# The end of a hybrid DiT block: all eight result tiles added to the residual by accumulating stores, and the last expert's rows closed behind the sixth tile

## The chip, the cores and the metric

The kernel runs on one core of one Trainium2 chip. The metric is the device time of one execution in microseconds (us). Three runs of the kernel before gave 1340.86, 1341.91 and 1342.51 us; the median is 1341.91 us. An execution taken by the profiler is the source of every row below.

## The reference, cut to what matters

One layer of a diffusion backbone on 1024 latent tokens of 1024 features. A token mixer gives a first residual sum `x`; then an expert-choice mixture of 16 experts runs on it, each expert on the 128 tokens that it chose, and its output is normed, scaled and added to `x`:

```python
def rms_norm(x, g):
    xf = x.astype(jnp.float32)
    y = xf * lax.rsqrt(jnp.mean(xf * xf, axis=-1, keepdims=True) + EPS)
    return (y * g.astype(jnp.float32)).astype(x.dtype)
...
    ye = jnp.einsum("becf,efd->becd", hid, w_down) * gate[..., None].astype(h.dtype)
    return jnp.zeros_like(h).at[bidx, idx].add(ye)
...
        y_lat = ec_moe(h_lat, router_w[l], exp_w_gate[l], exp_w_up[l], exp_w_down[l])
        x = x + mod_lat[5] * rms_norm(y_lat, norm_g[l, 3])
```

The change concerns the last line alone: norm the summed expert outputs, scale them, add the residual, store.

## The kernel before, in words

The tokens lie in eight tiles of 128 rows by 1024 float32 (one token a partition, 512 KB a tile). Earlier in the program GpSimd has stored the first residual sum, `x2`, into the result `out` in HBM, tile by tile; `x2` also stays in the on-chip memory.

The experts run one after the other on TensorE, which is in front of everything until it ends. The output of experts 0 to 13 is added row by row into `y_dram` in HBM by indirect accumulating stores. The last two experts (LE = 2, EL = 14) aren't stored there: their 128 rows each are closed by hand ("row 0" and "row 1" below). For that GpSimd fetches, for the tokens of expert 14 and of expert 15, the rows of `x2` out of `out` (`x2r`) and the rows of `y_dram` (`yr`).

The end then goes like this, each engine in its own written order, held together by semaphores:

- **SyncE (SP)** loads the eight tiles of `y_dram` into `yt` (L1078).
- **ScalarE (ACT)** takes for each tile the mean square and its root (`tile_root`, L1364 and L1366), and for rows 0 and 1 the same (`row_root`). Its order is tiles 0 to 3, row 0, tiles 4 to 7, row 1 (`RANK`).
- **VectorE (DVE)** takes the reciprocal of the root (L1549) and multiplies the tile by it and by the scaled gain `row5` (L1550); both together are `scaled`. Tiles 0 to 4 (`N_ACC = 5`) end there. For tiles 5 to 7 VectorE also adds `x2` (L1595). Between tile 4 and tile 5 it closes row 1's sum, as soon as TensorE's last expert is there (L1585, L1591). At the end `row_done` scales row 0 and row 1 and adds `x2r` (L1572). Each finished tile and row raises the semaphore `fin`.
- **GpSimd (POOL)** waits for `fin` and stores tiles 0 to 4 into `out` with an accumulating DMA (L1628): the DMA adds the tile to the `x2` that lies there. When all five accumulating stores and the three plain ones have landed (semaphores `out`, `out_full`), it overwrites the tokens of row 0 in `out` by an indirect store, waits for that, and then those of row 1 (L1657).
- **SP** stores tiles 5 to 7, whose sum is complete, with plain DMAs (L1083), and waits for all stores.

The two indirect stores come after all eight tiles, since they replace rows inside them; row 1 comes after row 0, since a token can be in both.

Of the kernel before, what the change touches and what calls it, by code (L numbers as in the profile page):

```python
# [8 lines left out]
ALU = mybir.AluOpType  # L9
# [6 lines left out]
def hybrid_block(nc, x, c, ctx, c_ctx, ada_w, ada_b, norm_g, w_in, conv_w, conv_b, dn_A_log, dn_dt_bias,  # L16
# [7 lines left out]
    NL, NC = T // P, TC // P  # L24
# [39 lines left out]
    with ExitStack() as es:  # L64
# [5 lines left out]
        def sem(name):  # L70
            if name not in sems:
                sems[name] = es.enter_context(nc.semaphore(name))
            return sems[name]
# [911 lines left out]
        assert NL * D == 2 * KD * F and EL % 2 == 0  # L985
        x2r, yr = (xs[EL % NX - 2], xs[EL % NX - 1]), (xs[EL % NX], xs[EL % NX + 1])
        assert NX == 4 and EL % NX == 2
        N_ACC = 5
        RANK = [0, 1, 2, 3, NL] + list(range(4, NL)) + [NL + 1]

        wo_k = w_out.rearrange("a (k p) n -> (a p) k n", p=P)
# [21 lines left out]
        def sp_tail(sp_):  # L1013

            for d in range(2):
                sp_.wait_ge(sem("s_kg"), turn(d, LAST))
                sp_.wait_ge(sem(f"st_o{d}"), 16 * (NL // 2 + 1))

            def load_xr(t):
                if t >= 2:  # L1020
                    sp_.wait_ge(sem("x2"), t - 1)
                sp_.dma_start(xr[t % 2], x_t[ORD[t]]).then_inc(sem(f"xr_in{t % 2}"), 16)

            def load(t):
                s = t % 2
                o = ORD[t]
                if t >= 2:
                    sp_.wait_ge(sem("fbT"), t - 1)
                    sp_.wait_ge(sem("mixz"), t - 1)
                for dst, src in ((fb[s], scan_dram[0, o]), (bb[s], scan_dram[1, o]), (zb_[s], z_dram[o]),  # L1030
                                 (zt_[s], zt_dram[:, :, cols(o)].rearrange("h e t -> e h t"))):
                    sp_.dma_start(dst, src).then_inc(sem(f"m_in{s}"), 16)
            load(0)
            load_xr(0)
            scan_store(sp_, steps[-2])
            scan_over(sp_)
            for h in range(2):
                sp_.dma_start(wo[:, :, h * 512:(h + 1) * 512], wo_k[:, :, h * 512:(h + 1) * 512])\
                    .then_inc(sem(f"wo_in{h}"), 16)
                if h == 0:  # L1040
                    load(1)
            scan_store(sp_, steps[-1])
            load_xr(1)
            scan_stored(sp_)
            for t in range(2, NL):
                load(t)
                load_xr(t)

            sp_.wait_ge(sem("h2ps"), NL)
            sp_.wait_ge(sem("mps"), NL)  # L1050
            for i in range(2):
                sp_.wait_ge(sem(f"h2_out{i}"), 16 * NL // 2)

            def load_in(e):
                s = e % 2
                for j, src in enumerate((wg_e, wu_e)):
                    if e >= 2:
                        sp_.wait_ge(sem("gu"), 2 * (e - 2) + j + 1)
                    sp_.dma_start(ew[s][j], src[e]).then_inc(sem(f"gu_in{s}"), 16)

            def load_down(e):
                if e >= 2:
                    sp_.wait_ge(sem("down"), e - 1)
                sp_.dma_start(ew[e % 2][2], wd_e[e]).then_inc(sem(f"d_in{e % 2}"), 16)


            load_in(0)
            for e in range(E_N):
                if e == 0:
                    sp_.wait_ge(sem("logit"), NL)  # L1070
                    sp_.wait_ge(sem("y_zero"), 32 * NL)
                if e + 1 < E_N:
                    load_in(e + 1)
                load_down(e)
            sp_.wait_ge(sem("y_sc"), 16 * EL)
            sp_.wait_ge(sem("gu"), 2 * EL + 2)
            for t in range(NL):
                sp_.dma_start(yt[:, t, :], y_t[t]).then_inc(sem(f"tile_in{t // 2}"), 16)  # L1078
            for i in range(LE):
                sp_.wait_ge(sem(f"xs_in{i}"), 16 * (E_N // NX + 1))  # L1080
            for t in range(N_ACC, NL):
                sp_.wait_ge(sem("fin"), t + 1)
                sp_.dma_start(out_t[t], yt[:, t, :]).then_inc(sem("out_full"), 16)  # L1083
            sp_.wait_ge(sem("out"), 16 * N_ACC)
            sp_.wait_ge(sem("out_full"), 16 * (NL - N_ACC))
            sp_.wait_ge(sem("out_rows"), 16 * LE)

        def pe_tail(pe):
# [314 lines left out]
        def dve_tail(dve, link):  # L1403
            v = nc.vector
# [142 lines left out]
            def scaled(i, src):  # L1547
                dve.wait_ge(sem("ysq"), 2 * RANK.index(i) + 2)
                link(v.reciprocal(rstd[:, i:i + 1], rstd[:, i:i + 1]))  # L1549
                return v.scalar_tensor_tensor(src, src, rstd[:, i:i + 1], row5, ALU.mult, ALU.mult)  # L1550
# [25 lines left out]
            dve.wait_ge(sem("ye"), EL + 1)  # L1576
            dve.wait_ge(sem(f"xs_in{EL % NX}"), 16 * (E_N // NX + 1))
            v.tensor_tensor(yr[0], yr[0], ye[EL % 2], ALU.add).then_inc(sem("rows"), 1)
            for t in range(2, N_ACC):
                scaled(t, yt[:, t, :]).then_inc(sem("fin"), 1)  # L1580
            dve.wait_ge(sem("down"), E_N)
            dve.wait_ge(sem(f"xs_in{EL % NX + 1}"), 16 * (E_N // NX + 1))
# [7 lines left out]
                hs_ = slice(h * 512, (h + 1) * 512)  # L1590
                ins = v.tensor_tensor(yr[1][:, hs_], yr[1][:, hs_], ps[4 + h][:], ALU.add)  # L1591
            ins.then_inc(sem("rows"), 1)
            for t in range(N_ACC, NL):
                link(scaled(t, yt[:, t, :]))
                v.tensor_tensor(yt[:, t, :], yt[:, t, :], x2[:, t, :], ALU.add).then_inc(sem("fin"), 1)  # L1595
            for i in range(LE):
                row_done(i)

        def pool_tail(pool):
            p = nc.gpsimd  # L1600
            scan_over(pool)
            for t in range(NL):
                if t == NL - 1:
                    pool.wait_ge(sem("h2"), NL)
                    p.tensor_tensor(h2[t % 2], h2[t % 2], rowv[:, 2, :], ALU.add).then_inc(sem("h2"), 1)
                pool.wait_ge(sem("h2"), t + 1 if t < NL - 1 else NL + 1)
                pool.dma_start(h2_t[ORD[t]], h2[t % 2]).then_inc(sem(f"h2_out{t % 2}"), 16)
                pool.dma_start(out_t[ORD[t]], x2[:, ORD[t], :]).then_inc(sem("x2_out"), 16)
            pool.wait_ge(sem("route"), 5)
            for i in range(2):  # L1610
                pool.wait_ge(sem(f"h2_out{i}"), 16 * NL // 2)
            pool.wait_ge(sem("y_zero"), 32 * NL)

            def gather(e):
                p.indirect_dma_start(xs[e % NX], None, h2_dram,
                                     bass.IndirectOffsetOnAxis(ap=idxT[:, e:e + 1], axis=0))\
                    .then_inc(sem(f"xs_in{e % NX}"), 16)
            for e in range(NX):
                gather(e)
            def rows_in(dst, src, e, k):  # L1620

                pool.wait_ge(sem("xsps"), 2 * (E_N - NX + k + 1))
                p.indirect_dma_start(dst, None, src, bass.IndirectOffsetOnAxis(ap=idxT[:, e:e + 1], axis=0))\
                    .then_inc(sem(f"xs_in{k}"), 16)

            def added(t):
                pool.wait_ge(sem("fin"), t + 1)
                pool.dma_start(out_t[t], yt[:, t, :], accum_op=ALU.add).then_inc(sem("out"), 16)  # L1628

            for e in range(EL):  # L1630
                if 1 <= e <= E_N - NX:
                    pool.wait_ge(sem("xsps"), 2 * e)
                    gather(e + NX - 1)
                if e == EL - 1:
                    pool.wait_ge(sem("x2_out"), 16 * NL)
                    for i in range(LE):
                        rows_in(x2r[i], out_rows, EL + i, EL % NX - 2 + i)

                pool.wait_ge(sem("ye"), e + 1)
                if e >= 1:  # L1640
                    pool.wait_ge(sem("y_sc"), 16 * e)
                p.indirect_dma_start(y_dram, bass.IndirectOffsetOnAxis(ap=idxT[:, e:e + 1], axis=0), ye[e % 2], None,  # L1642
                                     compute_op=ALU.add).then_inc(sem("y_sc"), 16)
            pool.wait_ge(sem("y_sc"), 16 * EL)
            for i in range(LE):
                rows_in(yr[i], y_dram, EL + i, EL % NX + i)
            for i in range(LE):
                pool.wait_ge(sem(f"xs_in{i}"), 16 * (E_N // NX + 1))
            for t in range(N_ACC):
                added(t)  # L1650
            pool.wait_ge(sem("out"), 16 * N_ACC)
            pool.wait_ge(sem("out_full"), 16 * (NL - N_ACC))
            for i in range(LE):
                pool.wait_ge(sem("fin"), NL + i + 1)
                if i > 0:
                    pool.wait_ge(sem("out_rows"), 16 * i)
                p.indirect_dma_start(out_rows, bass.IndirectOffsetOnAxis(ap=idxT[:, EL + i:EL + i + 1], axis=0), yr[i], None)\  # L1657
                    .then_inc(sem("out_rows"), 16)
# [862 lines left out]
```

## Time and profile before

| | |
|---|---|
| median of three runs | 1341.91 us (1340.86 to 1342.51) |
| the profiled execution's own time | 1342.35 us |
| its span, first to last instruction | 1340.6 us |
| lies around the span | 1.75 us |
| TensorE matmul busy | 1228.4 us, 92% of the span |
| VectorE, ScalarE, GpSimd busy | 57%, 32%, 17% |
| last matmul of the program ends | at 1313.85 us of the span |

The table says that TensorE fills nearly the whole span, but not its last 27 us: behind 1313.85 there is no matmul at all. The change is in that end, so the rows below come from the last 40 us, by their time from the span's start.

### The profile page before, as it was taken

What the parts mean: (1) busy time and instruction counts of PE and PEld (TensorE: products, weight loads), DVE (VectorE), ACT (ScalarE), POOL (GpSimd) and SP (SyncE); (2) the same over time, 40 slices, a digit from 0 to 9 for tenths busy, and PEclk for the clock granted to TensorE, in tenths of its full rate; (3) what the DMA queues carried; (4) which work ended last, traced back from release to release, by engine and by line L of the source; (5) the groups of instructions that cost most, each with busy time, mean ns of one, the idle gap of its engine ahead of it and who ended that gap; (6) DMA issues with size and microseconds to landing.
All of it is one profiled execution on the core that took longest, in us unless ns stands there. A gap on an engine that the chain in (4) does not pass through costs nothing.

```text
span 1340.6 us, 14739 instructions
## 1 busy us (share of the span) xinstructions
PE 1228.4 (92%) x5500; PEld 711.8 (53%) x5500; DVE 768.7 (57%) x1113; ACT 429.4 (32%) x1109; POOL 226.2 (17%) x205
## 2 busy tenths in 40 slices
PE   4999999999998999899999989981799999999992
PEld 3555555555544555588999744440444444444440
DVE  5299889887926778579898656647300101010116
ACT  5333232313111112567887545531101011010123
POOL 0300000020000021165677100001100101010112
PEclk9999999999998999999999999995799999999996
DMA  9923455442142443376766755526599999999967
GB/s 366 287 79 102 124 162 150 142 146 94 48 128 77 90 94 85 80 205 199 223 211 207 265 203 188 188 79 227 199 346 339 332 341 324 349 320 353 319 221 184
DMA packets 206164, 270.69 MB, mean 202 GB/s; under 512 B 73685, under 2 KB 122830, under 8 KB 206094
## 3 DMA queue, kind: packets, MB, share of 16 engines
q1 hardware_dynamic: 186182, 212.54, 48.2%
q0 software_dynamic: 13840, 50.86, 12.4%
q10 hardware_dynamic: 6072, 6.35, 1.4%
q8 instruction: 44, 0.72, 0.2%
q14 instruction: 26, 0.21, 0.1%
HBM read 217.75 MB, written 51.97 MB: 201 GB/s over the span
## 4 chain that ended last, share of the span: by engine, by line
PE 73%; DVE 13%; DMA 8%; SPq 2%; ACT 2%; issue 1%; POOLq 0%; DVEq 0%; ACTq 0%
PE ps L2045 18%; PE ps L1210 17%; PE ps L1233 8%; PE ps L1165 7%; PE ps L448 4%; PE ps L429 4%; DVE arena L2412 3%; DMA tok_dram<-arena 2%; DVE arena L2483 2%; DVE arena L2481 2%; DMA arena<-w_in 2%; DMA arena<-ada_w 1%; PE ps L522 1%; PE ps L1944 1%; PE ps L495 1%
## 5 line engine op out<-in xcount | busy, mean ns | idle before, releaser
L2045 PE MATMUL ps<-arena 128*128 128x512 f32 (+1 forms) x1072 | 424.9, 554 | 5.3 <-DMA arena<-w_in 5.3
L2045 PEld LDWEIGHTS ps<-arena 128*128 128x128 f32 x1072 | 201.6, 191 | 205.9 <-issue 195.4
L1210 PE MATMUL ps<-arena 128*128 128x512 f32 x512 | 226.8, 596 | 1.4 <-ACT arena L1359 1.4
L2412 DVE SCALAR_TENSOR_TENSOR arena<-arena,taps 128x1024 f32<-128x1024 f32 x160 | 207.5, 1297 | 5.5
L1210 PEld LDWEIGHTS ps<-arena 128*128 128x128 f32 x512 | 96.5, 191 | 116.6 <-issue 114.8
L1560 DVE TENSOR_TENSOR arena<-arena,ps 128x512 f32<-128x512 f32 x16 | 11.0, 688 | 223.3 <-PE ps L1210 223.3
L1165 PE MATMUL ps<-arena 128*128 128x512 f32 x256 | 115.5, 597 | 2.9 <-DMA arena<-w_out 2.9
L1233 PE MATMUL ps<-arena 128*128 128x512 f32 x256 | 112.5, 592 | 0.0
L448 PE MATMUL ps<-arena 128*128 128x128 f32 (+5 forms) x632 | 69.6, 253 | 7.6 <-DVE arena L658 3.9
L1233 PEld LDWEIGHTS ps<-arena 128*128 128x128 f32 x256 | 47.5, 190 | 54.0 <-issue 54.0
L1165 PEld LDWEIGHTS ps<-arena 128*128 128x128 f32 x256 | 46.5, 190 | 53.4 <-issue 49.5
L1377 ACT ACTIVATE arena<-ps 128x512 f32<-128x512 f32 x16 | 9.6, 598 | 198.7 <-PE ps L1210 198.7
L1642 POOL DMA_INDIRECT y_dram<-arena x14 | 22.3, 1594 | 289.5 <-DVE arena L1567 289.5
L448 PEld LDWEIGHTS ps<-arena 128*128 128x128 f32 (+4 forms) x632 | 62.4, 168 | 15.3 <-issue 8.7
L2227 ACT ACTIVATE arena<-arena,vcols 128x1280 f32<-128x1280 f32 (+1 forms) x20 | 25.9, 1297 | 137.0 <-DVE arena L2412 136.8
L1359 ACT ACTIVATE arena<-ps 128x512 f32<-128x512 f32 x32 | 19.0, 594 | 143.4 <-PE ps L1199 143.4
L1566 DVE TENSOR_SCALAR arena<-ps,arena 128x512 f32<-128x512 f32 x14 | 10.5, 750 | 91.7 <-PE ps L1233 91.7
L429 PE MATMUL ps<-arena 128*128 128x128 f32 x448 | 62.4, 282 | 0.2 <-DVE arena L669 0.2
L2428 DVE SCALAR_TENSOR_TENSOR arena<-arena,silu_c 128x256 f32<-128x256 f32 x112 | 57.0, 509 | 4.0
L1850 POOL DMA_DIRECT2D arena<-ada_w x16 | 14.4, 902 | 259.3 <-DVE arena L2428 217.9
L429 PEld LDWEIGHTS ps<-arena 128*128 128x128 f32 x448 | 55.3, 191 | 3.5 <-issue 1.5
L633 DVE TENSOR_TENSOR arena<-arena,neg_mask 128x512 f32<-128x512 f32 (+1 forms) x36 | 47.4, 1318 | 2.8 <-DMA arena<-g_dram 2.7
(336 smaller groups left out, 1579.2 us busy)
## 6 DMA issues: line engine op xcount, KB each, us to landing
arena<-exp_w_gate SPq DMA_DIRECT2D x16, 2048.0 KB, 11.1
arena<-exp_w_up SPq DMA_DIRECT2D x16, 2048.0 KB, 9.5
arena<-exp_w_down SPq DMA_DIRECT2D x16, 2048.0 KB, 10.8
arena<-ada_w POOLq DMA_DIRECT2D x16, 1024.0 KB, 6.4
arena<-w_in SPq DMA_DIRECT2D x28, 512.0 KB, 4.8
arena<-ada_w SPq DMA_DIRECT2D x4, 2048.0 KB, 19.6
arena<-x SPq DMA_DIRECT2D x16, 512.0 KB, 6.4
arena<-g_dram SPq DMA_DIRECT2D x16, 512.0 KB, 5.7
```

The source lines that it names most:

```text
L429: last = mm(out[:, h * P:(h + 1) * P], lhsT[:, h, :], rhs[:, h, :], start=True, stop=True)
L448: last = mm(heads(bA[d][:])[rows, h, cc], lhsT[k, h, rows], rhs[k, h, cc], start=True, stop=True)
L633: return nc.vector.tensor_tensor(out, out, bh(neg_mask[:, d, :], n), ALU.add)
L1165: last = mm(ps[2 + 2 * s + h][:], mixT[s][:, k, :], wo[:, k, h * 512:(h + 1) * 512], start=(k == 0), stop=(k == KD - 1))
L1210: last = mm(ps[gu_bank[s] + j][:], xsT[s][:, k, :], ew[s][j][:, k, :], start=(k == 0), stop=(k == KD - 1))
L1233: last = mm(ps[down_bank(e) + h][:], hidT[s][:, k, :], ew[s][2][:, k, h * 512:(h + 1) * 512], start=(k == 0), stop=(k == KF - 1))
L2045: last = mm(ps[3 * (m % 2) + gi][:, 0:w], wring[(m + 1) % NW][:, k, :], hT[:, k, o:o + w], start=(k == 0), stop=(k == KD - 1))
L2227: ins = a(dst, cacc[n_conv(mm) % 2][:, 0:w], ACT.Silu, bias=bcol)
L2412: ins = v.scalar_tensor_tensor(accg, cin_l[ci % 2][:, j // 3:j // 3 + GR, j % 3:j % 3 + GW], tp[:, j:j + 1], accg, ALU.mult, ALU.add)
L2428: ins = v.scalar_tensor_tensor(out, blk[:, k, :], silu_c[:, k, 0:1], out, ALU.mult, ALU.add)
L2481: link(v.tensor_tensor(tm, yo4[:, :, j, j + 1:BL].unsqueeze(3).to_broadcast([P, 3, n, j]), z4[:, :, j, 0:j].unsqueeze(2).to_broadcast([P, ...
L2483: link(v.tensor_tensor(z4[:, :, j + 1:BL, 0:j], z4[:, :, j + 1:BL, 0:j], tm, ALU.subtract))
```

## The change

All eight tiles now go through `scaled` alone and are stored by GpSimd's accumulating DMA; VectorE's additions of `x2` to tiles 5 to 7 are gone, and so are SP's three plain stores and the semaphore `out_full`. VectorE's `scaled` of tile 5 stands ahead of the closing of row 1's sum, no longer behind it.

```diff
-        N_ACC = 5
...
-            for t in range(N_ACC, NL):
-                sp_.wait_ge(sem("fin"), t + 1)
-                sp_.dma_start(out_t[t], yt[:, t, :]).then_inc(sem("out_full"), 16)
-            sp_.wait_ge(sem("out"), 16 * N_ACC)
-            sp_.wait_ge(sem("out_full"), 16 * (NL - N_ACC))
+            sp_.wait_ge(sem("out"), 16 * NL)
...
-            for t in range(2, N_ACC):
+            for t in range(2, 6):
                 scaled(t, yt[:, t, :]).then_inc(sem("fin"), 1)
...
             ins.then_inc(sem("rows"), 1)
-            for t in range(N_ACC, NL):
-                link(scaled(t, yt[:, t, :]))
-                v.tensor_tensor(yt[:, t, :], yt[:, t, :], x2[:, t, :], ALU.add).then_inc(sem("fin"), 1)
+            for t in range(6, NL):
+                scaled(t, yt[:, t, :]).then_inc(sem("fin"), 1)
...
-            for t in range(N_ACC):
+            for t in range(NL):
                 added(t)
-            pool.wait_ge(sem("out"), 16 * N_ACC)
-            pool.wait_ge(sem("out_full"), 16 * (NL - N_ACC))
+            pool.wait_ge(sem("out"), 16 * NL)
```

On VectorE, from tile 4's `scaled` to row 0's closing, the order was (the names in brackets are semaphores; `down` is TensorE's last expert, `ysq` ScalarE's root):

```order
L1549 RECIPROCAL rstd<-rstd 128x1 [waits ysq]
L1550 SCALAR_TENSOR_TENSOR arena<-arena,rstd 128x1024 [waits dve_chain]
L1585 SCALAR_TENSOR_TENSOR arena<-ps,arena 128x512 [waits xs_in3,down]
L1585 SCALAR_TENSOR_TENSOR arena<-ps,arena 128x512
L1591 TENSOR_TENSOR arena<-arena,ps 128x512 [waits affps,dve_chain]
L1591 TENSOR_TENSOR arena<-arena,ps 128x512
L1549 RECIPROCAL rstd<-rstd 128x1 [waits ysq]
L1550 SCALAR_TENSOR_TENSOR arena<-arena,rstd 128x1024 [waits dve_chain]
L1595 TENSOR_TENSOR arena<-arena 128x1024 [waits dve_chain]
```

and is now (tile 4, tile 5, row 1's sum, tile 6; the line numbers are those of the changed file, five lower here):

```order
L1544 RECIPROCAL rstd<-rstd 128x1 [waits ysq]
L1545 SCALAR_TENSOR_TENSOR arena<-arena,rstd 128x1024 [waits dve_chain]
L1544 RECIPROCAL rstd<-rstd 128x1 [waits ysq]
L1545 SCALAR_TENSOR_TENSOR arena<-arena,rstd 128x1024 [waits dve_chain]
L1580 SCALAR_TENSOR_TENSOR arena<-ps,arena 128x512 [waits xs_in3,down]
L1580 SCALAR_TENSOR_TENSOR arena<-ps,arena 128x512
L1586 TENSOR_TENSOR arena<-arena,ps 128x512 [waits affps,dve_chain]
L1586 TENSOR_TENSOR arena<-arena,ps 128x512
L1544 RECIPROCAL rstd<-rstd 128x1 [waits ysq]
L1545 SCALAR_TENSOR_TENSOR arena<-arena,rstd 128x1024 [waits dve_chain]
```

Tile 5's pair has moved ahead of row 1's sum, and the addition behind each of the last three pairs is gone.

On GpSimd's queue, from the fetching of the rows to the end, there stood:

```order
L1623 DMA arena<-y_dram,arena 128x1024 [waits xsps,y_sc]
L1623 DMA arena<-y_dram,arena 128x1024 [waits xsps]
L1628 DMA out<-arena 128x1024 [waits fin,xs_in1,xs_in0]
L1628 DMA out<-arena 128x1024 [waits fin] x4
L1657 DMA out<-arena 1024x1024 [waits fin,out_full,out]
L1657 DMA out<-arena 1024x1024 [waits out_rows,fin]
```

and now stands:

```order
L1617 DMA arena<-y_dram,arena 128x1024 [waits xsps,y_sc]
L1617 DMA arena<-y_dram,arena 128x1024 [waits xsps]
L1622 DMA out<-arena 128x1024 [waits fin,xs_in1,xs_in0]
L1622 DMA out<-arena 128x1024 [waits fin] x7
L1650 DMA out<-arena 1024x1024 [waits fin,out]
L1650 DMA out<-arena 1024x1024 [waits out_rows,fin]
```

Eight accumulating stores in a row instead of five, and the first indirect store waits for these eight alone.

## Rows read from the trace of the kernel before

**Rows 1.** The page, the chain of waits that ended last: shares by engine.
```profile
PE 73%; DVE 13%; DMA 8%; SPq 2%; ACT 2%; issue 1%; POOLq 0%; DVEq 0%; ACTq 0%
```

**Rows 2.** The end of that chain in order of time: start us, us, what.
```profile
1323.96 1.24 DVE arena L1595
...
1325.21 3.80 DMA out<-arena
...
1329.04 0.78 issue
1329.82 3.94 DMA out<-arena
...
1333.80 0.53 issue
```

**Rows 3.** Timeline of VectorE from tile 4 on: start us, us, instruction.
```profile
1313.30 1.28 DVE L1550 SCALAR_TENSOR_TENSOR arena<-arena,rstd 128x1024 f32<-128x1024 f32 x1
1314.50 1.41 DVE L1585 SCALAR_TENSOR_TENSOR arena<-ps,arena 128x512 f32<-128x512 f32 x2
...
1317.15 0.15 DVE L1549 RECIPROCAL rstd<-rstd 128x1 f32<-128x1 f32 x1
1317.34 1.28 DVE L1550 SCALAR_TENSOR_TENSOR arena<-arena,rstd 128x1024 f32<-128x1024 f32 x1
1318.65 1.22 DVE L1595 TENSOR_TENSOR arena<-arena 128x1024 f32<-128x1024 f32 x1
...
1329.26 1.23 DVE L1572 TENSOR_TENSOR arena<-arena 128x1024 f32<-128x1024 f32 x1
```

**Rows 4.** Timeline of ScalarE: tile 5's root.
```profile
1314.14 0.29 ACT L1366 ACTIVATE rstd<-ssq,eps 128x1 f32<-128x1 f32 x1
```

**Rows 5.** Timeline of GpSimd: the issue of tile 4's accumulating store.
```profile
1314.88 0.85 POOL L1628 DMA_DIRECT2D out<-arena  x1 [1.82 <-DVE arena L1550]
```

**Rows 6.** L1628 in five windows, the accumulating stores: issue in ns, start, landing.
```profile
L1628 POOL DMA_DIRECT2D out<-arena x1: 998/998/998, 1307.2 to 1307.2; - x1
...
DMA to landing us min/median/max: 6.6/6.6/6.6
...
L1628 POOL DMA_DIRECT2D out<-arena x2: 883/940/998, 1307.2 to 1308.3; - x2
...
DMA to landing us min/median/max: 6.6/8.0/9.5
...
L1628 POOL DMA_DIRECT2D out<-arena x1: 853/853/853, 1310.8 to 1310.8; - x1
...
DMA to landing us min/median/max: 9.4/9.4/9.4
...
L1628 POOL DMA_DIRECT2D out<-arena x1: 853/853/853, 1312.2 to 1312.2; - x1
...
DMA to landing us min/median/max: 10.5/10.5/10.5
...
L1628 POOL DMA_DIRECT2D out<-arena x1: 853/853/853, 1314.9 to 1314.9; - x1
...
DMA to landing us min/median/max: 11.2/11.2/11.2
```

**Rows 7.** L1078, the last of the eight loads from y_dram: start and landing.
```profile
L1078 SPq DMA_DIRECT2D arena<-y_dram x1: 464/464/464, 1298.0 to 1298.0; - x1
...
DMA to landing us min/median/max: 12.9/12.9/12.9
```

**Rows 8.** Timeline of SP's queue: the three plain stores.
```profile
1319.96 5.58 SPq L1083 DMA_DIRECT2D out<-arena  x3
```

**Rows 9.** Busy time by stage (last three columns: TensorE's clock, DMA share, GB/s).
```profile
1304.00:1308.00 4.00, 4.00 (x10) 1.71 (x9) 2.81 (x5) 3.96 (x8) 0.79 (x1) 1.00 1.03 420
...
1316.00:1322.00 6.00, 0.00 (x0) 0.00 (x0) 5.86 (x8) 2.58 (x6) 0.00 (x0) 0.65 1.04 206
...
1326.00:1327.00 1.00, 0.00 (x0) 0.00 (x0) 0.96 (x2) 0.00 (x0) 0.00 (x0) 0.50 1.00 401
```

## The prediction

> **What bounds the kernel now.** I read the page first, for the chain that ended last: TensorE has 73% of it [rows 1]. But the last matmul ends at 1313.85 us, and nothing in the diff stands ahead of the end, so I followed the chain from there. Its last pieces [rows 2] are what the change is about: VectorE adds `x2` to tile 7 until 1325.2; SP's plain store of that tile takes 3.80 us to land, at 1329.0; 0.78 us later GpSimd issues the indirect store of row 0, which lands 3.94 us after that; 0.53 us later comes the issue of row 1's store, and the end. So the path through the end is VectorE's queue, then one plain store, then two indirect stores in series. The reader should see that row 0's store starts when the *last of all eight* stores lands, whichever that is. The question is whether an accumulating store of tile 7 lands before 1329.0.
>
> Then I looked at what the accumulating stores do now, since VectorE hides them. Their starts and times to landing [rows 6] give landings at 1307.2 + 6.6 = 1313.8, 1308.3 + 9.5 = 1317.8, 1310.8 + 9.4 = 1320.2, 1312.2 + 10.5 = 1322.7 and 1314.9 + 11.2 = 1326.1. Each is issued within 1.4 to 2.7 us of the one before, but they land one behind the other and the time to landing grows: they queue. The windows tell at what rate [rows 9]. From 1316 to 1322 no other transfer can be moving: the last load from `y_dram` landed at 1298.0 + 12.9 = 1310.9 [rows 7], and the first plain store was only issued at 1319.96 [rows 8]. In that stretch the DMA engines are full (share 1.04) and move 206 GB/s. With loads ahead of it they move 420, and with plain stores alone behind it 401, at the same full share. So an accumulating store occupies the DMA engines for about twice as long per byte as a plain one.
>
> **VectorE's part.** Removed: three additions of 1.22 us [rows 3]. A `scaled` alone repeats at 1.39 us: 0.19 from reciprocal to product (1317.15 to 1317.34) and 1.20 from product to the next instruction (1313.30 to 1314.50). With tile 5 ahead of row 1's sum, tile 5's reciprocal can start at 1314.50; its root is there at 1314.14 + 0.29 = 1314.43 [rows 4], so the added wait costs nothing. Its product runs from 1314.69 to 1315.97. Queued behind it is row 1's sum, which starts 1.39 us later than before (its two inputs from TensorE are there already, so nothing else moves): the reciprocal behind it goes from 1317.15 to 1318.54. Tile 6's product ends at 1318.73 + 1.28 = 1320.0, tile 7's 1.39 us later, at 1321.4. Then row 0 and row 1 take a `scaled` with an addition each, 0.19 + 1.31 (1317.34 to 1318.65) + 1.22 = 2.7 us, and the last addition ends near 1326.8, where it ended at 1329.26 + 1.23 = 1330.5 [rows 3]. Who waits for row 1's sum: ScalarE's last squaring and root, which VectorE wants only near 1324, over 5 us after that sum. All this is 3.7 us gained on VectorE. It gains nothing by itself, because both rows wait for the eight tiles.
>
> **GpSimd's and SP's part.** SP's three stores go; nothing was queued behind them on SP but the final waits. GpSimd gets three more issues of 0.85 us; it issued tile 4's store 0.30 us after the product (1314.58 to 1314.88) [rows 5], so the new ones go out near 1316.3, 1320.3 and 1321.7. Tile 7 is thus issued 3.5 us sooner than the plain store at 1325.2. Behind them on GpSimd's queue are only the two indirect stores, which wait for the landings anyway, so the issues are hidden under the transfers.
>
> **The transfers.** This is the term that decides. At 1322.7 tile 3 has landed, and tiles 4 to 7 are all issued (the last at 1321.7), so four tiles are queued and the engines are never empty. The price of one such tile, between bounds: the two undisturbed steps between landings are 2.4 us (1317.8 to 1320.2) and 2.5 us (1320.2 to 1322.7); 524,288 bytes at 206 GB/s give 2.55 us; over the three steps from the first landing, which include the stretch shared with the loads, it is (1322.7 - 1313.8) / 3 = 2.97 us. The last step to 1326.1 was 3.4 us, but plain stores shared it. The low bound, if the plain rate held, is 524,288 bytes at 401 GB/s = 1.3 us. I take 2.5 us, by the undisturbed steps, since the changed kernel has no other transfer there. Tile 7 then lands at 1322.7 + 4 x 2.5 = 1332.7, where the last plain store landed at 1329.0: **3.7 us later**. What follows (0.78 + 3.94 + 0.53 us and row 1's store) is unchanged and moves with it. The gain of VectorE is covered by this queue: row 0 is ready near 1324.1 and waits almost 9 us.
>
> A page of the Trainium skill would give another sum. "DMA: Bandwidth & Descriptors", section "Anatomy of one DMA — SWDGE (gpsimd) path", prices a DMA at about 2.0 us fixed plus bytes at 436 GB/s, with no surcharge for adding: an estimate by it is 1.2 us a tile in a full queue, tile 7 at 1327.5, and a gain of 1.5 us. "Collectives: The Full Stack", section "The bandwidth ceiling: the fold count and why AG ≠ RS ≠ AR", says that a transfer with an add runs at half the rate since it reads two sources; by it the three tiles cost double. The trace sides with the second (206 against 401 GB/s) [rows 9].
>
> **Sum.** The span goes from 1340.6 to 1344.3; its own time from 1342.35 to 1346.05. The median of the runs is 0.44 us below that execution, so I predict 1341.91 + 3.7 = **1345.6 us**, 0.28% slower. About 0.2% (2.7 us) is what a measurement of this kernel can tell from no change.
>
> **The rivals.**
> (a) The queue is slower than its undisturbed steps. For it: 2.97 us a tile over the whole row of stores, with one step of 4.0 us. Against it: that step lies where loads still ran. It gives 1322.7 + 4 x 2.97 = 1334.6, 5.6 us later: 1347.5 us.
> (b) The change does not lose: an accumulating store costs by its bytes and the half rate belonged to the neighbours. Then four tiles at 1.3 us land at 1327.9, 1.1 us sooner: 1340.8 us, within 0.2%. Against it: no neighbour moved from 1316 to 1322. The loss stays within 0.2% whenever tile 7 lands before 1331.7, a step of 2.25 us or less; the smallest seen is 2.4.
> (c) Faster: the queue holds nothing back at all by then, and tile 7 lands as a lone store does, 3.80 us after its issue: 1321.7 + 3.8 = 1325.5, 3.5 us sooner, 1338.4 us. It decides for faster only if tile 7 lands before 1326.3, that is, four tiles in 3.6 us after tile 3. For it: VectorE does deliver 3.5 us sooner. Against it: tile 4 alone landed at 1326.1.
> (d) VectorE becomes the bound by row 1 closed 1.4 us later: row 1 would have to be later than row 0's landing near 1337; it is ready near 1326.8. I give it no chance.
>
> **How the numbers follow.** Forecast (steps of 2.25 to 2.75 us, 1344.6 to 1346.6) 0.70; (a) 0.10, and steps between that and the forecast's are in it; (b) with everything within 0.2% 0.17; (c) 0.03. Slower is 0.70 + 0.10 = 0.80, same 0.17, faster 0.03. The range reaches up to (a), 1347.6, and down into the upper half of (b), 1343.4: it leaves out the fast part of (b), (c), and the far end of (a), together under 2 in 10.
>
> **What the changed profile would show.** Right: accumulating stores 5 to 7 issued near 1316.3, 1320.3 and 1321.7; landings in steps of 2.5 us; the DMA share at 1.0 and some 205 GB/s without a break from 1316 to about 1332; GpSimd's first indirect store released near 1332.7 by a landing, and VectorE idle from 1326.8. Wrong: a rate well above 206 GB/s after 1322, when nothing else runs; stores issued later than computed (a wait in GpSimd's issue); or a last landing near or before 1329.

## The result, and the profile after

In 15 runs each, the changed kernel took 1346.48 us and the kernel before 1342.51 us (medians): 1.003 times as long, 95% interval 1.0016 to 1.0043. The forecast was 1345.6 us, 1343.4 to 1347.6, and slower. The profiled execution has a span of 1343.0 us against 1340.6.

The end of the chain of waits in the changed kernel (start us, us, what), which answers to [rows 2]:

```profile
1319.72 1.30 DVE arena L1545
1321.02 0.28 issue
1321.31 10.92 DMA out<-arena
1332.23 0.27 issue
1332.50 3.37 DMA out<-arena
...
1335.91 0.53 issue
```

VectorE is done with tile 7 at 1321.0 and its store is issued at once, but takes 10.92 us to land, where the plain store took 3.80. That landing releases the first indirect store. The two pieces behind it are shorter than in [rows 2]: 0.27 us for 0.78, and 3.37 for 3.94.

GpSimd's and VectorE's timelines (start us, us, instruction), which answer to [rows 5] and [rows 3]:

```profile
1315.88 0.85 POOL L1622 DMA_DIRECT2D out<-arena  x1 [0.54 <-DVE arena L1545]
1319.91 0.85 POOL L1622 DMA_DIRECT2D out<-arena  x1 [3.18 <-DVE arena L1545]
1321.31 0.85 POOL L1622 DMA_DIRECT2D out<-arena  x1 [0.54 <-DVE arena L1545]
1332.50 1.02 POOL L1650 DMA_INDIRECT out<-arena  x1 [10.34 <-DMA out<-arena]
```

```profile
1325.09 1.23 DVE L1567 TENSOR_TENSOR arena<-arena 128x1024 f32<-128x1024 f32 x1
```

VectorE has nothing left at 1326.3, 6 us before the landing that releases row 0.

Landings of tile 1's, tile 3's and tile 7's stores, by windows of L1622, which answer to [rows 6]:

```profile
L1622 POOL DMA_DIRECT2D out<-arena x1: 883/883/883, 1307.9 to 1307.9; - x1
DMA to landing us min/median/max: 9.1/9.1/9.1
...
DMA to landing us min/median/max: 10.2/10.2/10.2
...
L1622 POOL DMA_DIRECT2D out<-arena x1: 853/853/853, 1321.3 to 1321.3; - x1
DMA to landing us min/median/max: 10.9/10.9/10.9
```

Tile 1 lands at 1307.9 + 9.1 = 1317.0, tile 3 (issued at 1311.8) at 1322.0, tile 7 at 1332.2: 2.5 us for each of the two tiles up to tile 3 and (1332.2 - 1322.0) / 4 = 2.55 for each of the last four. Busy time by stage (last columns: DMA share, GB/s), which answers to [rows 9]:

```profile
1316.00:1322.00 6.00, 0.00 (x0) 0.00 (x0) 5.86 (x10) 2.18 (x6) 2.28 (x3) 0.64 1.06 209
1322.00:1328.00 6.00, 0.00 (x0) 0.00 (x0) 4.21 (x5) 0.00 (x0) 0.16 (x1) 0.50 1.06 210
1328.00:1331.00 3.00, 0.00 (x0) 0.00 (x0) 0.00 (x0) 0.00 (x0) 0.00 (x0) 0.50 0.77 152
1331.00:1332.00 1.00, 0.00 (x0) 0.00 (x0) 0.00 (x0) 0.00 (x0) 0.00 (x0) 0.50 0.07 12
```

The rate is that of before and doesn't rise once nothing else runs. It doesn't hold to about 1332, as the prediction had it: from 1331 on hardly anything moves (share 0.07), and tile 7 lands at 1332.2 all the same. So the landing comes over a microsecond after nearly all of the data have moved.

### The profile page after: what moved, and what is told of

It reads as the page before. It is cut to its first block, busy times and chain, and to the rows that moved or that the text cites. A ratio compares the mean times of both kernels' runs of the same rounds, so it can differ in the third digit from the quotient of the medians.

```text
span 1343.0 us, 14736 instructions
## 1 busy us (share of the span) xinstructions
PE 1229.6 (92%) x5500; PEld 712.3 (53%) x5500; DVE 757.9 (56%) x1110; ACT 429.6 (32%) x1109; POOL 228.3 (17%) x208
## 4 chain that ended last, share of the span: by engine, by line
PE 74%; DVE 12%; DMA 7%; ACT 3%; SPq 2%; issue 1%; POOLq 0%; DVEq 0%; ACTq 0%
PE ps L2038 21%; PE ps L1205 16%; PE ps L1228 7%; PE ps L1160 7%; PE ps L448 4%; PE ps L429 4%; DVE arena L2405 2%; DVE arena L2476 2%; DVE arena L2474 2%; DMA arena<-w_in 2%; PE ps L1937 1%; DMA arena<-ada_w 1%; PE ps L522 1%; PE ps L495 1%; PE ps L532 1%
## 5 line engine op out<-in xcount | busy, mean ns | idle before, releaser
L2394 DVE TENSOR_SCALAR arena<-arena,taps 128x256 f32<-128x256 f32 x14 | 6.6, 473 | 72.2 <-ACT arena L2114 35.5
```

## The experiments

The total times of all kernels here, the one before among them, spread over 4 to 13 us from run to run, so each ratio in the table is to runs of before taken with it. The profiles show one place of it: GpSimd's first fetch out of `y_dram`, up to which all kernels are the same, starts between 1294.7 and 1300.5 us of the span. So each profile was also read from that fetch to the end of the span ("the end" below). Release is the time from tile 0's product on VectorE (start) to the event that released row 0's indirect store.

| kernel | the end, us | release, us | ratio of the runs to before (95%) |
|---|---|---|---|
| before | 45.65 | 23.7 | |
| before, repeated | 44.44 | 22.6 | 0.9996 (0.9978 to 1.0013) |
| changed | 48.27 | 27.3 | 1.003 (1.0016 to 1.0043) |
| changed, repeated | 47.48 | 26.7 | 1.001 (0.9991 to 1.0029) |
| e1_plain | 40.53 | 19.3 | 0.9978 (0.9962 to 0.9995) |
| e2_old_order | 47.12 | 26.3 | 1.0019 (1.0006 to 1.0031) |
| e3_order_only | 45.66 | 23.3 | 0.9999 (0.9984 to 1.0014) |
| e4_six | 45.53 | 24.0 | 1.0005 (0.9992 to 1.0018) |
| e5_four | 45.40 | 23.8 | 1.0013 (0.9997 to 1.0029) |
| e6_busy | 47.81 | 26.0 | 1.0039 (1.0021 to 1.0056) |
| e7_slot | 44.42 | 23.1 | 1.0016 (0.9996 to 1.0035) |
| r_slot (the same) | 44.49 | 23.1 | 0.9999 (0.9984 to 1.0014) |
| e8_one_sem | 44.50 | 23.1 | 1.0016 (1.0001 to 1.0031) |
| e9_gpsimd_add | 43.21 | 21.8 | 0.9989 (0.9980 to 0.9999) |

**The same stores, plain.** Without the addition the tiles lack the residual, which this kernel leaves out.

```diff
-            pool.dma_start(out_t[t], yt[:, t, :], accum_op=ALU.add).then_inc(sem("out"), 16)
+            pool.dma_start(out_t[t], yt[:, t, :]).then_inc(sem("out"), 16)
```

> The changed kernel with GpSimd's eight tile stores left as they are in place and order, but plain instead of accumulating (the tiles then lack the residual, which is left out of the result). Theory (an accumulating store holds the DMA engines twice as long per byte): no queue builds up, tile 7 lands some 4 us after its issue near 1321.3, at about 1325.3, and the first indirect store follows; about 3.5 us less than before, near 0.997 of it, and about 7 us less than the changed kernel. Rival (GpSimd's own queue is what is slow, accumulating or not): tile 7 still lands near 1332, steps of 2.5 us, and the time stays at 1.003 of before.

```profile
1323.44 2.96 DMA out<-arena
1326.39 0.27 issue
1326.66 3.75 DMA out<-arena
```

The same eight stores from the same queue, and tile 7 lands 2.96 us after its issue, not 10.92, a microsecond sooner still than expected. So neither GpSimd's queue nor the number of its stores is slow; the addition is. The end is 7.0 to 7.7 us shorter than in the two profiles of the changed kernel.

**The two halves of the change.** First the stores without the new order, then the order without the stores:

```diff
-            for t in range(2, 6):
+            for t in range(2, 5):
                 scaled(t, yt[:, t, :]).then_inc(sem("fin"), 1)
...
-            for t in range(6, NL):
+            for t in range(5, NL):
                 scaled(t, yt[:, t, :]).then_inc(sem("fin"), 1)
```

> All eight tiles by accumulating stores, but row 1's sum closed behind the fifth tile as before, so only the stores' half of the change. Theory: the queue still sets the end, tile 7 lands near 1332.2, the same time as the changed kernel, about 1.003 of before. Rival (closing row 1 one tile later is what costs): the time falls back to that of before, 1.000.

```diff
             for t in range(2, N_ACC):
                 scaled(t, yt[:, t, :]).then_inc(sem("fin"), 1)
+            link(scaled(N_ACC, yt[:, N_ACC, :]))
+            v.tensor_tensor(yt[:, N_ACC, :], yt[:, N_ACC, :], x2[:, N_ACC, :], ALU.add).then_inc(sem("fin"), 1)
...
-            for t in range(N_ACC, NL):
+            for t in range(N_ACC + 1, NL):
```

> The kernel before with tile 5 scaled and added ahead of row 1's sum, tiles 5 to 7 still added by VectorE and stored plainly by SP, so only the order's half of the change. Theory: VectorE has the same work in all, the last plain store goes out near 1325.2 and lands near 1329; within 0.1% of before, 1.000. Rival (the order costs): up to 1.4 us of VectorE's time shows at the end, 1.001, or the whole 1.003.

The last store with the old order, then, with the order alone, the last plain store and row 0's indirect store:

```profile
1325.84 9.88 DMA out<-arena
```

```profile
1327.69 3.38 DMA out<-arena
...
1331.87 4.39 DMA out<-arena
```

The stores alone cost what the change costs, as far as the runs can tell (1.0019); the order alone shows no cost (0.9999). That its end is 45.66 us for 45.65 is chance: its release came 0.4 us sooner than in the first profile of before, and the indirect store behind it took 4.39 us instead of 3.94 (the reason is in "VectorE kept busy" below). The runs show no part of closing row 1 behind the sixth tile in the result.

**Six and four accumulating stores.**

```diff
-        N_ACC = 5
+        N_ACC = 6
```

> Six accumulating stores (tiles 0 to 5), tiles 6 and 7 added by VectorE and stored plainly, in the changed order of VectorE. Theory: VectorE is 1.2 us ahead of before, last plain issue near 1324.0; the transfers left at 1322.7 are two accumulating at 2.5 us and two plain at 1.3 us, so the last lands near 1330.3, 1.3 us later than before: about 1.001. Rival (one more accumulating store is hidden and only the full eight lose): 1.2 us less than before, 0.999.

In the kernel with four, tile 4 is scaled and added ahead of row 1's sum, in the same way as tile 5 in the order's experiment:

```diff
-        N_ACC = 5
+        N_ACC = 4
```

> Four accumulating stores (tiles 0 to 3); tile 4 too is added by VectorE and stored plainly by SP. Measured best in the profile, from GpSimd's first fetch out of y_dram to the end of the span (45.65 us before, 48.27 in the changed kernel). Theory: with five or fewer accumulating stores VectorE sets the end, so one more addition (1.2 to 1.3 us) makes the end that much later, some 46.9 us, about 1.001 of before in the runs. Rival (the accumulating queue is already the bound at five): one fewer at half price gives 1.2 us back, 44.4 us, 0.999.

Neither end fits its forecast to the microsecond, and the runs can't separate them from before. With six, the queue is the bound: the last plain store takes 5.39 us to land.

```profile
1328.84 5.39 DMA out<-arena
```

The release is 0.3 us later than in the first profile of before and 1.4 later than in the repeated one; the forecast of 1.3 had been worked out from one profile's landings. Against the first profile the end shows nothing of it, since the indirect store's issue takes 1.02 us here, with VectorE done, and took 1.56 there. With four, the profile tells what ended the wait:

```profile
1327.45 1.24 DVE arena L1572
...
1328.76 0.78 issue
1329.54 3.81 DMA out<-arena
```

Row 0's own addition (L1572) releases its store, no landing does. So with four stores VectorE is the bound, as forecast. Its release is 1.2 us later than in the repeated profile of before (next), where VectorE was the bound as well: that is the forecast price of one more addition. Against the first profile of before, where a landing was the bound, it is 0.1 us.

**Both once more.** The two kernels unchanged, with a profile each.

> The kernel before once more, for the spread of the same program: the work up to GpSimd's first fetch out of y_dram, which no kernel here changes, began its end anywhere between 1294.7 and 1299.9 us of the span in the profiles so far. Theory (in the kernel before VectorE sets the end, so a slow spell among the first accumulating stores is hidden): first fetch to end of span 45.7 us again within 0.4, whatever the start. Rival (the end varies as much as the start): off by over 1 us. The runs: 1.000.

> The changed kernel once more. Theory (the whole row of accumulating stores is on the path, so the step between the first two landings, 2.5 to 4.0 us so far, shows in the end): first fetch to end of span 47.0 to 48.5 us, that is 1.4 to 2.8 us over before, and less of it where that step is short; the rest of the 4 us between the medians of the runs lies ahead of the end, in the part that is the same in both. Rival (the end itself costs 4 us and the one profile was a lucky one): 49.5 us or more. The runs: 1.001 to 1.003.

```profile
1330.64 1.24 DVE arena L1572
...
1331.95 0.78 issue
1332.73 3.81 DMA out<-arena
```

These lines are from the kernel before, repeated: this time row 0's addition released the store, and the end was 1.2 us shorter. The forecast of 45.7 us failed, and with it the theory that VectorE alone sets the end and hides the accumulating stores: it fits this profile, but in the first one the last plain store took 3.80 us to land, against 2.9 to 3.0 from GpSimd's queue with little ahead of it, so a piece of the queue showed. The changed kernel repeated:

```profile
1326.97 10.33 DMA out<-arena
1337.30 0.27 issue
1337.58 3.36 DMA out<-arena
```

Its end is 47.48 us, inside its forecast. Over the two pairs of profiles the change costs (48.27 + 47.48 - 45.65 - 44.44) / 2 = 2.8 us in the end, between 1.8 and 3.8 by pairing. The rest of the 4.0 us between the medians doesn't show in these profiles' ends; the second set of runs gives 1.7 us (1346.49 against 1344.82), which its interval (0.9991 to 1.0029) can't tell from none.

**VectorE kept busy.** The first indirect store's issue had shrunk from 1.56 to 1.02 us. This is the row of before:

```profile
1329.82 1.56 POOL L1657 DMA_INDIRECT out<-arena  x1 [14.08 <-DMA out<-arena]
```

```diff
             for i in range(LE):
                 row_done(i)
+            for i in range(8):
+                link(v.tensor_tensor(x2[:, 0, :], x2[:, 1, :], x2[:, 2, :], ALU.add))
```

> The changed kernel with eight more additions of two tiles in the on-chip memory on VectorE behind the last row (their sum goes nowhere), so that VectorE is busy until about 1337 us, over the time at which GpSimd issues the first indirect store. Theory (an instruction of VectorE that runs when GpSimd begins an indirect store holds up its issue to its end; in the kernel before the issue took 1.56 us, in the changed kernel 1.02): the first indirect store's issue takes 1.4 to 2.2 us instead of 1.02 and ends 0.9 us after an addition of VectorE's; up to 1.2 us later in the end for each of the two indirect stores that meets one. Rival (the longer issue of before came from its extra wait or from the SP stores): the issue stays at 1.0 us.

GpSimd and VectorE in this kernel:

```profile
1336.42 1.01 POOL L1652 DMA_INDIRECT out<-arena  x1 [9.03 <-DMA out<-arena]
1340.58 1.80 POOL L1652 DMA_INDIRECT out<-arena  x1 [3.14 <-DMA out<-arena]
```

```profile
1331.47 10.04 DVE L1593 TENSOR_TENSOR arena<-arena 128x1024 f32<-128x1024 f32 x8
```

Half as expected at first sight: the first issue took 1.01 us, the second 1.80. The eight additions start every 1.26 us, so the first issue met one that ended 0.05 us later, at 1336.47, and the second met the last, which ends at 1341.51: the issue ends 0.87 us behind it, at 1342.38. In before it ends at 1331.38, 0.89 us behind the end of the addition that was running (1330.49, [rows 3]). The same count gives 0.88 in the kernel with plain stores, 0.89 with the order alone, 0.90 with four stores, and 0.86 to 0.90 in all ten profiles in which half a microsecond or more of a VectorE instruction was left when the issue began. With VectorE idle the issue takes 1.01 to 1.02 us, also in the kernel with six stores, whose indirect store has the extra wait of before; so the wait isn't what lengthens it. An indirect store waits for the end of VectorE's running instruction, then needs 0.9 us. The other way round nothing is held: in the repeated profile of before VectorE's next addition began at 1333.30, while the issue ran until 1334.16, and took its usual 1.23 us.

The Trainium skill, "SBUF — State Buffer", section "Who interferes with whom", says that a VectorE instruction with two inputs in the on-chip memory contends with a GpSimd instruction that reads there, and not with one that only writes. The trace agrees for the indirect stores and in the one direction; no run shows what the issue reads. The same section tells of a probe in which `tensor_tensor` did not stall a DMA. The direct stores here agree with that, the indirect ones don't.

**One count for all stores.** The kernel before, with tiles 5 to 7 stored plainly by GpSimd:

```diff
-                sp_.dma_start(out_t[t], yt[:, t, :]).then_inc(sem("out_full"), 16)
...
-            pool.wait_ge(sem("out"), 16 * N_ACC)
-            pool.wait_ge(sem("out_full"), 16 * (NL - N_ACC))
+            pool.wait_ge(sem("out"), 16 * NL)
```

> The kernel before with the plain stores of tiles 5 to 7 issued by GpSimd instead of SP, so that its first indirect store waits for one count less (no separate semaphore for SP's stores). Theory: the 0.78 us between the last landing and the indirect store's issue fall to 0.27 us, as in the changed kernel, 0.5 us gained less some 0.3 us for the issue from GpSimd; within 0.1% of before. Rival (the 0.78 us had to do with VectorE's work): it stays at 0.78 us.

```profile
1327.72 2.89 DMA out<-arena
1330.62 0.28 issue
1330.89 3.81 DMA out<-arena
```

0.78 us fell to 0.28 with VectorE's work as it was, so this half microsecond belongs to the extra wait. The traces tell a little more. Ahead of the first indirect store GpSimd has a wait instruction of its own; here it is in before (L1654) and in the changed kernel (L1647), with its ns and its start:

```profile
L1654 POOLq EVENT_SEMAPHORE  x1: 1172/1172/1172, 1327.9 to 1327.9; - x1
```

```profile
L1647 POOLq EVENT_SEMAPHORE  x1: 17/17/17, 1323.7 to 1323.7; - x1
```

In before this instruction is held until the last landing, and the store behind it starts 0.78 us later. In the changed kernel it is through long before, the store itself meets the landing, and starts after 0.27. The count of semaphores alone doesn't decide it: row 1's store waits for two in every kernel, has such an instruction right behind row 0's landing, and starts 0.78 to 0.80 us after that landing in all 14 profiles. No run turns the order of the waits round, so this reading is not tested.

The runs (1.0016) go the other way than its end (44.50) and lie outside the forecast 0.1%; its end equals that of before repeated, so nothing is gained for certain.

**Fewer accumulating stores, in two steps.** First tile 3 added in VectorE's idle time and one count for all:

```diff
-            for t in range(N_ACC):
-                added(t)
+            for t in range(NL):
+                if t in (0, 1, 2, 4):
+                    added(t)
+                else:
+                    pool.wait_ge(sem("fin"), t + 1)
+                    pool.dma_start(out_t[t], yt[:, t, :]).then_inc(sem("out"), 16)
...
+                if t == 3:
+                    link(ins)
+                    ins = v.tensor_tensor(yt[:, t, :], yt[:, t, :], x2[:, t, :], ALU.add)
```

> Accumulating stores for tiles 0, 1, 2 and 4 only; tile 3 is added by VectorE in its idle 1.2 us ahead of tile 4, tiles 5 to 7 as before; the plain stores go from GpSimd's queue too, so that one semaphore covers all eight. Theory: VectorE's last plain store goes out when it did before, fewer bytes are queued ahead of it and it lands 3.0 us after its issue (as the plain store from GpSimd's queue did with nothing ahead), and the first indirect store follows 0.3 instead of 0.8 us later: 1 us less than before, about 44.6 us from the first fetch to the end. The runs can hardly tell that (0.999). Rival (the indirect store then meets more of VectorE's row 1 and the gain is lost there): 45.6 us, 1.000.

> The kernel with accumulating stores for tiles 0, 1, 2 and 4 once more, since its profile's end was 1.2 us shorter than before and its runs 0.16% longer. Theory (the runs' difference is the spread of the part ahead of the end): first fetch to end of span 44.4 us within 0.4 and the runs within 0.15% of before on either side. Rival (the shorter end is paid for ahead of it): the runs are again 1.0016 or more of before.

Twice an end of 44.4 to 44.5 us, as forecast, but the runs gave 1.0016 once and 0.9999 once: no difference that they can tell. Nor is tile 3's move what the end shows: one count for all, with five accumulating stores, ended at 44.50 with the same release (23.1). Then, on top, tile 5 scaled ahead of row 1's sum, as in the change, and its addition on GpSimd beside that sum:

```diff
+                if t == 5:
+                    p.tensor_tensor(yt[:, t, :], yt[:, t, :], x2[:, t, :], ALU.add).then_inc(sem("y5"), 1)
+                    pool.wait_ge(sem("y5"), 1)
```

> Accumulating stores for tiles 0, 1, 2 and 4 as in the slot kernel; tile 5 is scaled by VectorE ahead of row 1's sum (the order of the change) and its residual added by GpSimd while VectorE closes row 1's sum; tiles 3, 6 and 7 added by VectorE; one semaphore for all stores. Theory (with few accumulating stores VectorE's additions set the end): one addition less on VectorE's path, 1.2 us less than the slot kernel, 43.2 us from GpSimd's first fetch to the end of the span (slot 44.4 and 44.5; before 45.7 and 44.4), the runs 0.998 to 1.000 of before. Rival (GpSimd's addition of some 2.3 us slows VectorE's instructions beside it): VectorE's row 1 sum takes over 3.5 instead of 2.7 us and the end is 44.5 us or more.

```profile
1315.96 2.35 POOL L1655 TENSOR_TENSOR arena<-arena 128x1024 f32<-128x1024 f32 x1 [0.33 <-DVE arena L1546]
```

```profile
1315.80 1.40 DVE L1585 SCALAR_TENSOR_TENSOR arena<-ps,arena 128x512 f32<-128x512 f32 x2
1317.23 1.29 DVE L1591 TENSOR_TENSOR arena<-arena,ps 128x512 f32<-128x512 f32 x2
1318.63 1.28 DVE L1546 SCALAR_TENSOR_TENSOR arena<-arena,rstd 128x1024 f32<-128x1024 f32 x1
```

GpSimd's 2.35 us lie wholly beside row 1's sum, which takes its usual 2.7 us; these instructions of VectorE have one of their inputs from TensorE (`ps`). The end is 43.21 us, 1.2 less than the slot kernel, which is one addition of VectorE's. It is the shortest end in the table, from one profile; the runs give 0.9989 (0.9980 to 0.9999), just clear of no difference.

## Why the prediction was right

The direction and the mechanism held, and the time lies in the range; one piece of the sum was off, and the one profile of before on which the sum stands was not quite what I took it for. That the medians differ by 4.0 us where the sum had 3.7 is in part luck: with the piece put right the sum is 2.6.

- **VectorE's part** came out to half a microsecond: tile 7's product ends at 1321.0 and the last addition at 1326.3, both some 0.4 us before the computed times, as is the whole end. The gain of 3.7 us is there and is covered by the queue.
- **GpSimd's issues** lie at 1315.9, 1319.9 and 1321.3, again 0.4 us early; the further issues cost nothing. (Of the issues before, the closest two are 1.1 us apart, not 1.4; nothing rests on it.)
- **The transfers** decide, as predicted. From tile 1's landing on, a tile takes 2.5 us: six tiles from 1317.0 to 1332.2. Counted from tile 0's product, the last landing is 27.3 us, against 23.7 for the last plain store before: 3.6 us, predicted 3.7. The plain stores show that it is the addition, not GpSimd's queue. The window from 1316 to 1322, from which the prediction took the rate of 206 GB/s, was not as free of other stores as it says, since the first plain store was issued at 1319.96. The rate stands all the same, as these two parts of it show:

```profile
1316.00:1320.00 4.00, 0.00 (x0) 0.00 (x0) 3.90 (x7) 2.58 (x6) 0.00 (x0) 0.72 1.04 207
1320.00:1322.00 2.00, 0.00 (x0) 0.00 (x0) 1.97 (x2) 0.00 (x0) 0.00 (x0) 0.50 1.03 205
```

- **"What follows is unchanged and moves with it"** was the step that failed: the issue's 0.78 us became 0.27, and the 3.94 us to row 0's landing became 3.37, so 1.1 us came back. One wait less stands in front of the indirect store, and VectorE no longer has an instruction running when it is issued. The prediction took both pieces over as fixed without asking what they depend on. With it the sum is 2.6 us for this pair of profiles; the two pairs' mean is 2.8.
- **Rival (a)**, slow steps: did not come as a price of 2.97 us a tile, but the spell between the first two landings is real and varies. Tile 1's landing came 10.4 to 12.5 us behind tile 0's product in the 13 profiles with accumulating stores. In the four with eight accumulating stores, the release is that time plus six steps of 2.5 within 0.2 us, so the spell shows in the end; with five it does so only in part. What makes it long or short stays open.
- **Rival (b)**, price by bytes, is refuted by the rate of 209 to 210 GB/s with nothing else moving. **(c)** is what the plain stores do: tile 7 landing 2.96 us after its issue, and 0.9978 of before. **(d)** did not occur.

The size of the runs' difference is less sure than its sign: 4.0 us in one set, 1.7 in the other, 2.8 in the ends. The sign is clear of the spread in the first set alone; the ends of both pairs and the old order with the same eight stores (1.0006 to 1.0031) bear it out.

## What to carry to other kernels

Moving an addition from a vector engine into a store doubled what that store takes of the DMA engines (206 to 210 GB/s for 401 at a full share); it pays only as long as these have room before the store's completion is needed, so count the queue to the last landing and not the instructions saved. What shortened the end beyond before's was not one accumulating store fewer, but one addition off VectorE, put on an idle engine beside work that it didn't disturb (1.2 us in one profile, hardly to be seen in the runs). Where the total's spread is larger than the effect, measure the changed stretch itself in several profiles, from an event that the change can't touch.

## What the runs showed that I had not expected

- An indirect store that GpSimd issues while VectorE runs a two-input instruction waits for its end: 1.4 to 2.0 us instead of 1.0, while the direct stores' issue (0.85 us) beside such instructions was not held.
- Between the last event and the issue of an indirect store lie 0.78 to 0.80 us where a wait instruction of its own stood in front until that event, and 0.27 where the store itself met it. A third semaphore brought the first about, and row 1's store has it with two.
- GpSimd's plain stores are issued in 0.53 to 0.60 us, the accumulating ones in 0.85 to 1.00.
